# Hybrid encoder step on eight cores: the token norms of the first stage made one tile ahead of the transposes instead of two

**Profile.** How to read it: one execution, slowest core, us unless ns; L and a number is a source line. 1 busy time by engine, 2 the same in 40 slices (tenths; PEclk the granted TensorE clock), 3 DMA queues, 4 the chain that set the end, 5 groups by cost and what they waited for, 6 DMA issues and landing times.

```text
span 2130.9 us, 47518 instructions; the slowest of 8 cores (2109.7 to 2130.9 us)
## 1 busy us (share of the span) xinstructions
PE 2030.7 (95%) x16290; PEld 1336.3 (63%) x16290; DVE 629.3 (30%) x1321; ACT 829.3 (39%) x2231; POOL 499.0 (23%) x690
## 2 busy tenths in 40 slices
PE   3799999999999999999988999999999999999997
PEld 2665756656657677777865478887444444445564
DVE  3751111111111344444454531104332221111114
ACT  2627666666566543435363235554000000001111
POOL 1014444435344211110101001115333333310000
PEclk9999999999999999999998999999999999999999
DMA  8843445334524556353597644554664556427553
GB/s 202 254 90 55 78 77 87 57 70 87 87 55 76 88 109 94 70 104 82 111 205 162 165 123 74 82 76 84 108 107 70 99 92 110 72 41 162 126 119 152
DMA packets 103794, 221.61 MB, mean 104 GB/s; under 512 B 16270, under 2 KB 39814, under 8 KB 98310
## 3 DMA queue, kind: packets, MB, share of 16 engines
q0 software_dynamic: 63936, 142.63, 40.7%
q1 hardware_dynamic: 36870, 73.70, 10.9%
q10 hardware_dynamic: 2752, 2.13, 0.3%
HBM read 328.46 MB, written 32.57 MB: 169 GB/s over the span
## 4 chain that ended last, share of the span: by engine, by line
PE 89%; ACT 3%; issue 3%; DMA 2%; DVE 2%; POOL 0%; ACTq 0%; DVEq 0%; POOLq 0%
PE bank L1946 19%; PE bank L820 16%; PE bank L807 13%; PE bank L1879 9%; PE bank L2191 9%; PE bank L1638 4%; PE bank L1100 2%; PE bank L1225 2%; PE bank L1368 2%; PE bank L1295 1%; DMA arena<-w_in 1%; PE bank L1181 1%; DMA o_sv<-arena 1%; PE bank L833 1%; PE bank L1185 1%
## 5 line engine op out<-in xcount | busy, mean ns | idle before, releaser
L1946 PE MATMUL bank<-arena 128*128 128x480 bf16 x2048 | 420.5, 366 | 0.0
L820 PE MATMUL bank<-arena 128*128 128x256 bf16 (+1 forms) x3392 | 402.9, 276 | 18.4 <-DMA arena<-w_in 6.1
L820 PEld LDWEIGHTS bank<-arena 128*128 128x128 bf16 x3392 | 329.7, 99 | 79.5 <-issue 26.4
L1946 PEld LDWEIGHTS bank<-arena 128*128 128x128 bf16 x2048 | 197.7, 98 | 208.8
L807 PE MATMUL bank<-arena 128*128 128x480 bf16 (+2 forms) x1664 | 301.0, 334 | 0.4 <-issue 0.2
L807 PEld LDWEIGHTS bank<-arena 128*128 128x128 bf16 x1664 | 151.8, 98 | 124.9 <-issue 3.9
L505 POOL DMA_DIRECT2D arena<-w_in x192 | 105.3, 563 | 491.3 <-PE bank L1876 209.1
L1879 PE MATMUL bank<-arena 128*128 128x256 bf16 x1792 | 199.9, 274 | 0.0
L2191 PE MATMUL bank<-arena 128*128 128x448 bf16 (+2 forms) x1120 | 194.8, 337 | 0.0
L1879 PEld LDWEIGHTS bank<-arena 128*128 128x128 bf16 x1792 | 175.2, 98 | 22.6 <-issue 0.4
L1339 ACT ACTIVATE arena<-arena 128x512 bf16<-128x512 f32 (+1 forms) x224 | 131.9, 635 | 142.6 <-DVE arena L1317 140.4
(11 more groups left out here) (199 smaller groups left out, 2206.7 us busy)
## 6 DMA issues: line engine op xcount, KB each, us to landing
arena<-w_in POOLq DMA_DIRECT2D x320, 256.0 KB, 7.1
arena<-xall SPq DMA_DIRECT2D x23, 1024.0 KB, 9.0
arena<-w_out POOLq DMA_DIRECT2D x12, 896.0 KB, 12.5
arena<-csk POOLq DMA_DIRECT2D x16, 512.0 KB, 6.2
arena<-csv POOLq DMA_DIRECT2D x16, 512.0 KB, 6.7
arena<-cfk POOLq DMA_DIRECT2D x16, 512.0 KB, 8.6
arena<-cfv POOLq DMA_DIRECT2D x16, 512.0 KB, 7.8
arena<-w_out POOLq DMA_DIRECT2D x8, 1024.0 KB, 13.2
```

Of the source, the lines that this page charges most:

```text
L820: ins = pe.matmul(out=bk[0:rows, 0:264 if n == 1 else 256], lhsT=hT[:, c, t0:t0 + rows], rhs=w[:, c, :], start=(c == 0), stop=(c == 15))
L1946: ins = pe.matmul(out=o, lhsT=slab[:, k, wc], rhs=h1T[:, k, t0:t1], start=(k == 0), stop=(k == 15))
```

**Timings so far.**

| | before |
|---|---|
| time, median of 3 runs | 2132.39 us (2131.63 to 2136.84) |
| time of the profiled execution | 2132.54 us |
| its span, slowest core (core 3, odd) | 2130.9 us |
| spans of even cores 0, 2, 4, 6 | 2127.1, 2115.1, 2125.5, 2109.7 us |
| spans of odd cores 1, 3, 5, 7 | 2129.8, 2130.9, 2129.3, 2125.5 us |
| busy share of the span | PE 95%, PEld 63%, ACT 39%, DVE 30%, POOL 23% |
| chain that ended last, by engine | PE 89%, ACT 3%, issue 3%, DMA 2%, DVE 2% |
| PE busy tenths, 40 slices of 53 us | 3799999999999999999988999999999999999997 |

**Reference program.**

```python
def rmsnorm(x, g):
    x32 = x.astype(jnp.float32)
    y = x32 * lax.rsqrt(jnp.mean(x32 * x32, axis=-1, keepdims=True) + RMS_EPS)
    return (y * g.astype(jnp.float32)).astype(x.dtype)

# layer 0: projection of the normed tokens, two attentions, output projection, residual
fq, fk, fv, fz, logf_p, sq, sk, sv, sz = ab_project(rmsnorm(hp, norm0_g), w_in0, b_forget)
...
hp = hp + jnp.einsum('bsn,nd->bsd', mix, w_out0)
fox_k_prompt, fox_v_prompt, fox_logf_prompt = fk, fv, logf_p
sb_k_prompt, sb_v_prompt = sk, sv
# layer 1: a gated MLP with a spatial mix, then the final rmsnorm
...
```

**Patch.** At step N(p) ScalarE makes the norm of position p+1 instead of p+2; at the first step it makes those of positions 0 and 1 instead of 0, 1 and 2. The norms are the same ones, each is one step later in ScalarE's order, and no other engine's order changes. So the norm of position p+1 now stands behind the staging copies of position p-2, where before it stood ahead of them, behind those of position p-3.

```diff
     def act_norm0(act, p):
-        for k in (range(3) if p == 0 else (p + 2,)):
+        for k in (range(2) if p == 0 else (p + 1,)):
             if k >= NPOS:
                 continue
             rows = tile_rows(NORM_ORDER[k])
```

**Forecast.** It took the odd core as bound by ScalarE's and VectorE's round over owned tiles, and by stores. Seven longer turns add 15 us, the sample tile returns about 1, about 14 stay: 2145 us, range 2138 to 2152 us.

**Outcome.** The kernel now needs 1.1% more time.

| | before | after |
|---|---|---|
| time, median of the runs taken side by side | 2134.61 us | 2159.47 us |
| ratio after to before, 95% interval | | 1.0112 (1.0098 to 1.0127) |
| spans of even cores 0, 2, 4, 6 | 2127.1, 2115.1, 2125.5, 2109.7 us | 2123.5, 2122.3, 2130.7, 2119.3 us |
| spans of odd cores 1, 3, 5, 7 | 2129.8, 2130.9, 2129.3, 2125.5 us | 2155.6, 2151.3, 2154.8, 2152.9 us |
| first score matmul of the attention (L1100), odd cores | 149.10, 147.32, 146.52, 144.75 us | 170.25, 170.10, 171.56, 169.73 us |

The change makes the kernel slower by 1.1%, about 24 us of 2132 (21 to 27 by the interval). Each median is over four runs, of which one (2271.9 us before, 2466.3 us after) was slow; the ratio is that of the other three. On the odd cores the first attention matmul comes 21.2, 22.8, 25.0 and 25.0 us later, 23.5 on average. Their spans grew by 24.8 us on average.

A forecast was written before the change was run, and what follows sets the result against it.

The forecast's parts named there:

- The length of the turn: Odd cores, owned tiles: norm to xn 2.77 us, to value copy's end 3.95, staging copies 1.94; with a handover 8.7 us.
- the seven turns: Odd core, owned positions: seven turns of the closed loop take 61 us instead of 45.6, so +15 us.
- what comes behind the last staging copy: Behind the owned positions: no staging copy in the way and TensorE full, so about 14 us stay to the end.
- the light sample tile: Sample tile in the first stage: it is lighter, which gives about 1 us back.
- Stores: Owned tiles: the slower round lets stores land between turns, so their waits mostly disappear inside it and do not add.
- the stated way to no slowdown: The 11.06 us store was the true limit, its wait covers the loop; time near 2134 us; within 0.3%: chance 0.08.
- Even cores: Query tiles between positions hide part of the loop: half as much loss estimated as on odd cores; they were ahead anyway.

**Why the direction was right and the size too small.**

The prediction said slower, 2145 us, a loss of about 13 us. The loss is about 24 us, all of it set by the odd cores, and 2159.5 us lies above the stated range.

**The main cause.** The change put the norm of position p+1 (a position is one token tile) behind ScalarE's staging copies of p-2, the second copies that an owned tile gets for its store. These wait for VectorE's value copy of p-2, and this stands in VectorE's order behind the `xn` of p (the tile scaled by its norm), which needs the norm of p. So on owned tiles a position takes a whole turn of this loop. In the changed kernel the norms of core 3 are 8.8 us apart, before it was 6.5 us on average. With the staging copies and their stores left out, the kernel with norms one ahead took 2125.8 us and the one with norms two ahead 2124.5 us: what is left of the change's 24 us, 1.3 us, is within the noise. Of the 23.5 us by which the odd cores' first attention matmul came later, 16.4 had built up by the last staging copy, turn by turn, and 6.9 right behind it. That both engines work strictly in the order of the program is all that the loop needs. The Trainium skill, PSUM — Partial Sum Buffer, section "Engine vs sequencer instructions", says the same: the queues of ScalarE and VectorE are "strict FIFO". The trace agrees: ScalarE stands idle for 4.28 us ahead of a staging copy whose value copy is not made, with the next norm behind it in the queue.

**The length of the turn was right.** The prediction added 2.77, 3.95 and 1.94 us to 8.7 us; measured 8.79. It said 61 us for the seven turns against 45.6 before; measured 61.8. The turns began 1.3 us earlier, so at the last staging copy core 3 was 15.0 us late (106.24 against 91.25 us), where the prediction had 15. The other odd cores were 14.1, 18.7 and 17.8 us late there, so over the four the turns cost 16.4 us, 1 to 2 us more than predicted.

**The step that failed: what comes behind the last staging copy.** The prediction said that behind the owned positions no staging copy stands in the way, so that only the 14 or 15 us of the turns stay. But the last copies themselves still stand before a norm. Before, that norm was the one of position 11, and the transposes of 10 and the `hT` of 9 were done: TensorE started the value tile of position 9 0.35 us after the copy. Now it is the norm of position 10, and behind it come its `xn` and the `hT` of 9 (the transposed tile that the value tile is made from): TensorE starts 7.24 us after the copy. This tail adds 6.9 us, on each of the four odd cores. The prediction compared the ends of the two stretches by ScalarE's norms and did not see that they are norms of different positions. With ScalarE made to catch up by one norm at position 8 on the odd cores, all else as in the changed kernel, the time fell from about 2159 to 2151.3 us, and the value tile of 9 came 5.0 us sooner behind that of 8.

**A small term that was missing: the clock.** TensorE's granted clock on core 3 was 0.82 in the seven turns, before 0.99, and 0.77 in the 15 us behind them, before 0.89. In the turns that costs nothing, since TensorE is not on the loop: VectorE waits there only for ScalarE's norms. In the tail it does: TensorE had stood idle for 4.31 us before the transposes of 10, and the 16 matmuls of a value tile took 3.68 us behind them, at full clock 1.96. The kernel before had 3.61 us at the same tile, so against it only the query tile's 4.29 instead of 3.46 us is new, 0.9 us. The Trainium skill, TensorE: Matmul & The Clock Gate, "Part 1: The HAM clock gate", has two levels, 2.4 GHz and half of it; the 3.68 against 1.96 us agree with that.

**The sum as it should have been, core 3:** 15.0 us at the last staging copy, 6.9 us of tail, 0.9 us of clock: 22.8 us. The first attention matmul is 22.8 us later (147.32 to 170.10 us). On the other odd cores turns and tail give 21.0, 25.6 and 24.7 us against 21.2, 25.0 and 25.0 measured, so the clock adds next to nothing there. No run changed the clock by itself. The 1 us that the prediction gave back for the light sample tile did not show: the two turns around it took 7.7 and 9.9 us, 8.8 on average.

**Stores: right.** The prediction held that the store waits would vanish inside the longer turn and not add. With seven staging buffers instead of three the changed kernel kept its time within 3 us (2156.9 us, seven turns in 61.3 us), while the kernel before became 5 to 7 us faster (2128.7 us, 4.5 us from norm to norm). So the stated way to no slowdown, that stores were the true limit anyway, was not what happened: they were worth 5 to 7 us to the open round, and the closed loop took that room and much more.

**Even cores: the size near, the reason only in part.** The prediction gave them half of the odd cores' loss, as query tiles between the positions would hide part of the loop. Their first attention matmul came 10.1, 7.8, 11.9 and 9.9 us later, and they never set the time: the slowest ended at 2130.7 us, the odd ones at 2151 to 2156. But the query tiles did not shorten the turns, which took 8.8 to 9.7 us there too, and the norm of the last position came 15.0 to 17.8 us later. On core 2 it came 15.0 us later and its transposes 10.8 us later: before the change TensorE was busy with other tiles and took these transposes up 11.7 us after the norm's start, after it 7.5 us. So part of the delay went into a lead that the norms had over TensorE. Behind the last position no norm follows, so there is no tail. This is read from the traces and not tried by itself. The even spans grew by less, from -3.6 to +9.6 us; what gave time back later is open.

**What to carry to other kernels.**

Where two in-order engines feed each other, the lead between them decides whether the round is a pipeline or a loop. Write down, for each engine, what stands ahead of an instruction in its order, and follow it back until it either leaves the round or closes: a closed turn costs the sum of its parts (8.8 us here), an open one only the busiest engine's work (4.5 us here, without store waits).
When the lead changes, also count what happens where the stretch ends, and name the item (here the position) that stands at each end before and after: a delay of one item in the order shows once more there, as the latency from that item to the engine that sets the end.
A side job such as a staging copy that waits for another engine should not stand ahead of work that this engine needs next.

**What the runs showed that was not expected.**

Without store waits, or without staging copies, the kernel before gained only some 5 to 8 us, though seven rounds of an odd core, each about 2 us shorter, should have given 14. With seven buffers the last staging copy of core 3 ended 14 us sooner (77.2 against 91.3 us), but its first attention matmul came only 6.7 us sooner (140.6 against 147.3). In between the chain stands for 16 us (60.3 to 76.3) at the small loads that SyncE's queue issues ahead of an input tile, and the tile behind them landed at 83 us. The kernel before issued the same loads from 65.7 to 79.2 us, and no norm waited for the tile behind them. Without staging copies the same norm waited too, 8.91 us with norms two ahead and 8.22 us with norms one ahead. A shorter round uncovers the next wait at once. No run moved these loads, so what another place in the queue would give is open.
